# Attention shift, late normalisation, own sums and weight rounding rearranged in a hybrid encoder block

### Which function is being tuned?

```python
D_MODEL, SEQ, N_META, N_HEADS, HEAD_DIM, D_FF = 1024, 2048, 16, 8, 64, 2688   # all float32
z = rmsnorm(h, norm1_g) @ w_in                # q, k, v, 8 gate logits, pooling input u
# forgetting attention, s <= t, F = cumsum(log_sigmoid(f_logit)):
p = softmax(where(causal, q @ k.T / sqrt(64) + F[t] - F[s], NEG_BIG)); a = p @ v
# pooling: trailing mean over 2, 4, 8, 16 frames minus the frame, a map per group, a scale
h = h + concat([a, pool]) @ w_out
up = causal_dwconv(rmsnorm(h, norm2_g) @ w_up, conv_w, conv_b)   # 3 taps
h = h + (silu(up[..., :D_FF]) * up[..., D_FF:]) @ w_down
return rmsnorm(h, normf_g)[:, N_META:]
```

### What does the change do?

Eight parts. (1) One running maximum per head instead of two that alternate and are merged. (2) The shift is spread by three matmuls whose stationary operand is the column of maxima broadcast, against minus the identity; the diagonal on VectorE goes, and so does one of three row operations. (3) Each head's weighted values go straight to `cat32` one head later, its sums to a row of their own, and three of the four normalisations move into head 7, where reciprocals of heads 0 to 5 are ready. (4) The sums of squares of the own frames are added by VectorE. (5) The other sums' matmuls stand elsewhere in TensorE's order (STATS_AFTER, and inside the last own unit). (6) The remainders of the last two v weights move from GpSimd to VectorE, and those of two early MLP weights to behind the second norm. (7) In an MLP step ScalarE rounds two of the three weights ahead of silu and the first of the next step behind it. (8) Maxima, turn, spread, copies and early out weights have new places in the heads.

```diff
...
+STATS_AFTER = {0: 3, BLOCKS - 2: 2}
...
-OUT_EARLY = {3: (AT["pool", 0], AT["out", 0]), 5: (AT["out", 1], AT["out", 2])}
+OUT_EARLY = {3: AT["pool", 0], 4: AT["out", 0], 5: AT["out", 1], 6: AT["out", 2]}
...
-    return (i < FIRST or i >= LATE) and STREAM[i] not in (("v", 2), ("v", 3))
+    return i < FIRST or i >= LATE
...
-MAX_HALVES = [[x for x in range(NS) if 1 + x * 21 // NS == half] for half in range(2 * NS)]
-TURN_AT, SPREAD_AT = 12, 14
+MAX_HALVES = [[x for x in range(NS) if 3 + x * 18 // NS == half] for half in range(2 * NS)]
+TURN_AT, SPREAD_AT = 11, 13
 WSUM_TILE = 15
-COPY_AT = {0: (1, 4), 1: (2, 4), 2: (4, 1), 3: (4, 4), 4: (6, 1), 5: (6, 4), 6: (7, 4)}
-INV_AT = {0: (3, NS - 1), 1: (5, NS - 1), 2: (7, 1)}
-RECIP_AT = [6, 8, 10, 13, 15, 16]
-RECIPS = len(RECIP_AT)
+COPY_TILE = 4
+RECIP_AT = [(4, 12), (4, 14), (4, 15), (5, 12), (5, 14), (5, 15), (6, 12), (6, 14), (6, 15), (7, 0), (7, 1), (7, 2)]
+RECIPS = len(RECIP_AT) // 2
+NORM_TILE = {1: 0, 2: 1, 4: 2}
...
+LOWS_BY_MIX = 6
...
-            add_squares(own_sq, UN, 0)
+            pool.wait_ge(add_done, 3)
             add_squares(x_sq, block_cols(0)[1], 1)
-            split_lo(AT["v", 2])
-            split_lo(AT["v", 3])
...
             def copy_o(h):
                 rows = head_rows(h)[0]
-                row = 64 + 32 * (h % 2)
+                row = sum_row(h)
                 act.wait_ge(pv_done, NS * (h + 1))
-                if h >= 2:
-                    act.wait_ge(norm_done, h // 2)
-                else:
-                    act.wait_ge(sums_set, 1)
-                nc.scalar.activation(o_sb[rows, :], o_ps[h % 2][0:HD, 0:QN], ACT.Copy).then_inc(o_copied, 1)
-                nc.scalar.activation(sums[row:row + 1, :], o_ps[h % 2][HD:VD, 0:QN], ACT.Copy).then_inc(o_copied, 1)
+                act.wait_ge(sums_set, 1)
+                nc.scalar.activation(cat32[rows, h // 2, :], o_ps[h % 2][0:HD, 0:QN], ACT.Copy).then_inc(o_copied, 1)
+                nc.scalar.activation(sums[row:row + 1, h // 4, :], o_ps[h % 2][HD:VD, 0:QN], ACT.Copy) \
+                    .then_inc(o_copied, 1)
...
+                early = 2 if b in STATS_AFTER else 0
+                values_out(b, part=range(early))
                 root(rstd[:, xs(b + 1)[0]], b + 2)
-                values_out(b)
+                values_out(b, part=range(early, 6))
...
-                    for done in COPY_AT:
-                        if COPY_AT[done] == (h, n):
-                            copy_o(done)
-                    if h + 1 in OUT_EARLY and n in (8, 10):
-                        split_hi(OUT_EARLY[h + 1][(n - 8) // 2])
+                    if h and n == COPY_TILE:
+                        copy_o(h - 1)
+                    if h + 2 in OUT_EARLY and n == 14:
+                        split_hi(OUT_EARLY[h + 2])
...
+            for i in step_splits(0)[:1]:
+                split_hi(i)
             for j in range(FT):
-                ahead = step_splits(j)
-                for i in ahead[:1]:
+                for i in step_splits(j)[1:]:
                     split_hi(i)
                 s = j % 2
                 act.wait_ge(conv_done[0], j + 1)
                 nc.scalar.activation(cv[0][s][:, :], cv[0][s][:, :], ACT.Silu).then_inc(silu_done, 1)
-                for i in ahead[1:]:
+                for i in step_splits(j + 1)[:1] if j + 1 < FT else []:
                     split_hi(i)
                 act.wait_ge(prod_done, j + 1)
...
             def maxima(h, x):
-                n, r = MAX_ORDER[x], run[h % 2][x % 2]
+                n, r = MAX_ORDER[x], run[h % 2]
                 c0, key_gate = first_query(n), gate8[:, n, h:h + 1]
                 dve.wait_ge(max_done, NS * h + x + 1)
                 ps = max_ps[(NS * h + x) % 3]
-                if x < 2:
-                    if h >= 2 and x == 0:
+                if x == 0:
+                    if h >= 2:
                         dve.wait_ge(turn_done, h - 1)
                     nc.vector.tensor_scalar(r[:, :], ps[:, 0:QN], key_gate, None, ALU.add).then_inc(max_read, 1)
                 else:
-                    dve.wait_ge(max_read, NS * h + x - 1)
+                    dve.wait_ge(max_read, NS * h + x)
                     nc.vector.scalar_tensor_tensor(r[:, c0:QN], ps[:, c0:QN], key_gate, r[:, c0:QN], ALU.add, ALU.max) \
                         .then_inc(max_read, 1)
-                if x == NS - 1:
-                    both = run[h % 2]
-                    dve.wait_ge(max_read, NS * (h + 1))
-                    nc.vector.tensor_tensor(both[0][:, :], both[0][:, :], both[1][:, :], ALU.max).then_inc(run_done, 1)
             def tops(h):
                 dve.wait_ge(turn_done, h + 1)
                 nc.vector.tensor_reduce(top[:, 0:3], turn_ps[:, 0:3 * P].rearrange("p (t c) -> p t c", t=3), AX_X,
                                         ALU.max).then_inc(top_done, 1)
-                dve.wait_ge(top_done, h + 1)
-                nc.vector.tensor_tensor(diag[:, 0:2 * P].rearrange("p (t c) -> p t c", t=2),
-                                        ident[:, :].rearrange("p (t c) -> p t c", t=1).to_broadcast([P, 2, P]),
-                                        top[:, 0:2].rearrange("p (t c) -> p t c", c=1).to_broadcast([P, 2, P]),
-                                        ALU.mult).then_inc(diag_done, 1)
-                nc.vector.tensor_scalar(diag[:, 2 * P:QN], ident[:, P - REST:P], top[:, 2:3], None, ALU.mult) \
-                    .then_inc(diag_done, 1)
             def shifts(h):
                 _, hi, lo = head_rows(h)
                 dve.wait_ge(spread_done, h + 1)
-                nc.vector.tensor_copy(shift_hi[lo:lo + 1, :], turn_ps[lo:lo + 1, 0:QN]).then_inc(shift_step, 1)
                 nc.vector.tensor_copy(Q2[hi:hi + 1, h, :], turn_ps[hi:hi + 1, 0:QN]).then_inc(shift_done, 1)
-                dve.wait_ge(shift_step, h + 1)
-                nc.vector.tensor_tensor(Q2[lo:lo + 1, h, :], turn_ps[lo:lo + 1, 0:QN],
-                                        shift_hi[lo:lo + 1, :].bitcast(F32), ALU.subtract).then_inc(shift_done, 1)
-            def reciprocals(p, x, n=1):
-                dve.wait_ge(o_copied, 4 * (p + 1))
-                part = slice(x * QN // RECIPS, (x + n) * QN // RECIPS)
-                nc.vector.reciprocal(sums[64:P, part], sums[64:P, part]).then_inc(recip_done, n)
+                dve.wait_ge(shift_done, 2 * h + 1)
+                nc.vector.tensor_tensor(Q2[lo:lo + 1, h, :], turn_ps[hi:hi + 1, 0:QN],
+                                        Q2[hi:hi + 1, h, :].bitcast(F32), ALU.subtract).then_inc(shift_done, 1)
+            def reciprocals(x):
+                part = slice(x % RECIPS * QN // RECIPS, (x % RECIPS + 1) * QN // RECIPS)
+                if x < RECIPS:
+                    dve.wait_ge(o_copied, 2 * 4)
+                    nc.vector.reciprocal(sums[:, 0, part], sums[:, 0, part]).then_inc(recip_done, 1)
+                else:
+                    dve.wait_ge(o_copied, 2 * 6)
+                    nc.vector.reciprocal(sums[0:64, 1, part], sums[0:64, 1, part]).then_inc(recip_done, 1)
+            def last_reciprocals():
+                dve.wait_ge(o_copied, 2 * HEADS)
+                nc.vector.reciprocal(sums[64:P, 1, :], sums[64:P, 1, :]).then_inc(recip_done, 1)
             def normalise(p):
                 dve.wait_ge(sums_spread, p + 1)
-                nc.vector.tensor_tensor(cat32[:, p, :], o_sb[:, :], turn_ps[:, 0:QN], ALU.mult).then_inc(norm_done, 1)
+                nc.vector.tensor_tensor(cat32[:, p, :], cat32[:, p, :], turn_ps[:, 0:QN], ALU.mult).then_inc(norm_done, 1)
...
-            for i in range(AT["q", 1], AT["u", 2]):
+            split_lo(AT["q", 1])
+            split_lo(AT["q", 2])
+            dve.wait_ge(sq_done, 1)
+            for step, left in enumerate((4, 2, 1)):
+                if step:
+                    dve.wait_ge(add_done, step)
+                nc.vector.tensor_tensor(own_sq[:, 0:left, :], own_sq[:, 0:left, :], own_sq[:, left:2 * left, :],
+                                        ALU.add).then_inc(add_done, 1)
+            for i in range(AT["q", 3], AT["u", 2]):
...
+                    for i in range(AT["v", 1], FIRST):
+                        split_lo(i)
...
-                split_lo(LATE + 2 + m)
+                if m < LOWS_BY_MIX:
+                    split_lo(LATE + 2 + m)
                 if m >= 2:
                     add_square(m - 1)
             add_square(KT - 1)
-            for i in range(LATE + 2 + KT, AT["gate", 0] + AHEAD):
-                split_lo(i)
+            split_lo(LATE + 2 + LOWS_BY_MIX)
...
+                if j == 0:
+                    split_lo(AT["gate", 2])
+                    split_lo(AT["value", 2])
...
+                    if u == OWN_UNITS - 1 and k == KT // 2:
+                        stats(x_sq, block_cols(0)[1], 1)
...
-                    if b + 1 < BLOCKS and (t, e) == (block_tiles(b)[0], 1):
+                    if b + 1 < BLOCKS and v - units_before(b) == STATS_AFTER.get(b, 1):
...
```

(124 more changed lines are left out.)

7 lines of the change are left out of this document (removed).

### What did one profiled run look like?

One profiled execution on the slowest core, in us unless ns is written; L12 is line 12 of the kernel. 1 busy time (PEld: TensorE's weight loads), 2 busy tenths in 40 slices (PEclk: granted clock), 3 DMA queues, 4 the chain that ended last, 5 costly groups with the idle time before them and its releaser, 6 DMA issues.

```text
span 596.8 us, 10498 instructions; the slowest of 8 cores (591.4 to 596.8 us)
## 1 busy us (share of the span) xinstructions
PE 551.9 (92%) x4088; PEld 522.0 (87%) x4088; DVE 387.0 (65%) x725; ACT 283.3 (47%) x544; POOL 120.3 (20%) x87
## 2 busy tenths in 40 slices
PE   1989899999999899999888989989999999999984
PEld 1989799999999899888777878989899999999973
DVE  3896715324324625766857674677888889888984
ACT  6654342251351564277765667564334443444333
POOL 0432744220220411335526330000000000000000
PEclk9989899999999999999998999998999999999997
DMA  8935202102012000111411142664445665566511
GB/s 222 306 99 175 71 2 71 51 21 71 7 65 90 2 1 35 37 37 40 112 28 36 37 121 79 181 207 153 146 146 176 191 192 180 176 181 193 181 45 71
DMA packets 24017, 63.22 MB, mean 106 GB/s; under 512 B 1824, under 2 KB 11168, under 8 KB 23328
## 3 DMA queue, kind: packets, MB, share of 16 engines
q1 hardware_dynamic: 23968, 62.55, 35.0%
HBM read 57.27 MB, written 1.05 MB: 98 GB/s over the span
## 4 chain that ended last, share of the span: by engine, by line
PE 46%; DVE 26%; issue 8%; ACT 7%; POOL 2%; DMA 1%; DVEq 0%; ACTq 0%
PE bank L1304 15%; PE bank L1234 14%; DVE cv L1174 7%; PE bank L1386 6%; DVE slot_v_lo L875 5%; DVE slot_k_lo L875 4%; DVE cv L1171 3%; PE bank L1376 2%; PE bank L1335 2%; ACT slot_v_hi L643 2%; PE bank L1377 2%; ACT slot_k_hi L643 2%; POOL x_sq L518 2%; DVE cv L1195 1%; DVE up L1161 1%
## 5 line engine op out<-in xcount | busy, mean ns | idle before, releaser
L1304 PE MATMUL bank<-WV_hi,xT_hi 128*128 128x260 f32 x272 | 79.1, 291 | 0.9 <-POOL WV_lo L509 0.9
L718 ACT ACTIVATE prob<-bank,gate 128x260 f32<-128x260 f32 (+3 forms) x136 | 56.1, 425 | 47.3 <-PE bank L1377 27.3
L1304 PE MATMUL bank<-WV_hi,xT_lo 128*128 128x260 f32 x272 | 77.7, 286 | 0.0
L1304 PE MATMUL bank<-WV_lo,xT_hi 128*128 128x260 f32 x272 | 77.4, 285 | 0.0
L1234 PE MATMUL bank<-xT_hi,WK_hi 128*128 128x256 f32 (+1 forms) x256 | 73.1, 286 | 0.0
L1234 PE MATMUL bank<-xT_lo,WK_hi 128*128 128x256 f32 (+1 forms) x256 | 72.3, 282 | 0.0
L1234 PE MATMUL bank<-xT_hi,WK_lo 128*128 128x256 f32 (+1 forms) x256 | 72.0, 281 | 0.0
L1386 PE MATMUL bank<-prob,V 128*65 128x260 f32 (+3 forms) x272 | 69.4, 339 | 2.2 <-ACT sums L731 2.2
L518 POOL TENSOR_TENSOR x_sq<-x_sq 128x1024 f32<-128x1024 f32 (+5 forms) x24 | 36.3, 1514 | 104.4 <-ACT x_sq L649 103.2
L1304 PEld LDWEIGHTS bank<-WV_hi,xT_hi 128*128 128x128 f32 x272 | 51.9, 191 | 1.2 <-POOL WV_lo L509 1.0
L1304 PEld LDWEIGHTS bank<-WV_lo,xT_hi 128*128 128x128 f32 x272 | 51.9, 191 | 0.2
(11 more groups left out here) (208 smaller groups left out, 1622.0 us busy)
## 6 DMA issues: line engine op xcount, KB each, us to landing
raw_late<-in_w_gate SPq DMA_DIRECT2D x21, 512.0 KB, 3.6
raw_late<-in_w_value SPq DMA_DIRECT2D x21, 512.0 KB, 4.8
raw_late<-in_w_down SPq DMA_DIRECT2D x21, 512.0 KB, 3.5
x_raw<-in_xb SPq DMA_DIRECT2D x7, 1024.0 KB, 5.7
K<-K SPq DMA_DIRECT2D x8, 516.0 KB, 4.2
raw_late<-in_w_out SPq DMA_DIRECT2D x5, 512.0 KB, 6.3
raw_first<-in_w_v SPq DMA_DIRECT2D x3, 520.0 KB, 6.5
raw_first<-in_w_q SPq DMA_DIRECT2D x3, 512.0 KB, 11.4
```

The lines of the kernel that those rows point to most:

```text
L718: nc.scalar.activation(prob[s % PROBS][:, c0:QN], score_ps[s % 3][:, c0:QN], ACT.Exp, scale=SCALE, bias=gate[:, n, h:h + 1]).then_inc(exp_ ...
L1304: mm = nc.tensor.matmul(v_ps[v % 4][:, 0:VH], xT.part(a)[:, k, f0:f0 + P], WV.part(c)[:, w0:w0 + VH], start=k == 0 and y == 0, stop=k == K ...
```

### How fast was the old version?

| | |
|---|---|
| median of three runs | 594.43 us |
| lowest run | 593.82 us |
| profiled execution, its own time | 598.51 us |
| span of its slowest core (core 2) | 596.8 us |
| spans of the other seven cores | 591.4 to 592.7 us |
| busy share of TensorE, VectorE, ScalarE, GpSimd | 92, 65, 47, 20% |
| granted clock, core 2 / median of each die | 0.979 / 0.986 and 0.988 |
| own units and the stream of blocks | about 15 to 250 us |
| attention | about 250 to 370 us |
| out-projection; MLP; last norm | 370 to 404; to 588; to the end |

### Did it help?

Change in run time: -3.0%.

The changed kernel takes 577.48 us (median) against 594.7 us before on the same chip, a ratio of 0.9702 with a 95% interval of 0.9661 to 0.9742: about 3% faster. Of each kernel's executions those in which the cores of one die ran at a lower granted clock are left out of ratios and comparisons (638.02 us before and 599.4 us after; without them the medians are 594.43 and 577.24 us).

The account below looks back on a forecast made before the run. TensorE was taken to set the time nearly everywhere, so only its idle or low-clock stretches could gain: 7 + 3 + 2 + 3 + 0.5 - 2.5 - 2 = 11 us, giving 583.5 us, between 577 and 590.

Parts of the forecast that it names:

- three of those waits: TensorE's counted waits: 5.0 us for attention's diagonal, 4.5 us for sums of squares, 2.4 us before the second norm.
- MLP, the step that failed: MLP: TensorE has almost no idle time, so rounding weights ahead of silu gains only 0.5 us.
- 2 for the norm: Before the second norm: TensorE's 2.4 us wait loses two splits ahead of it, a gain of 2 us.
- Sums of squares, 3 us forecast: Three TensorE waits for GpSimd, 4.5 us: VectorE adding the first and later places for the others save 3 us.
- Attention, 7 us forecast before costs: Attention: of TensorE's 10.7 us idle, 4 us would be left, a gain of 7 us.
- The cost charged for the denser, dependent maxima: Attention heads: 17 maxima in nine dependent tile steps, with the spread's extra weight loads, cost 2.5 us.
- Clock, 3 us forecast: Stretches at clock 0.89 and 0.83 lose 1.7 and 3.4 us along with idle time; 3 us come back.
- The charge of 2 us for waits that only move: Place not named: 2 us deducted from the gain for waits that move instead of going.
- The way to the other side: Attention: maxima chain lags TensorE, seven turns each wait 2 us longer, clock falls; 599 us, no separate chance given.

### Why was the prediction wrong?

The direction was right, and so was the plan to count what TensorE waits for, but the size was too small: 11 us were forecast, 17.2 were measured (594.43 to 577.24 us). The largest chance, 0.55, stood for a time within 2% of the kernel before. The main cause of the gain is that TensorE's waits in three stages that do not depend on each other went nearly all: on the slowest core, start left out, 23.9 us of waits became 2.8, and the span fell by 21.4 us. The forecast had counted three of those waits, 11.9 us in all. With only the attention parts of the change the kernel took 588.36 us, with only the projection parts 590.21, with only the MLP parts 589.81, each against 594.74. Averaged over all executions compared, the three alone take 14.6 us off the median core's span and the whole change 18.1; most of the rest, an estimated 3 us, is granted clock, which came back only with all of them.

- **MLP, the step that failed.** "In the MLP TensorE has almost no idle time, so rounding ahead of silu is worth 0.5", with 2 for the norm; the MLP became 7.3 us shorter. With ScalarE's old rounding order put back into the changed kernel, the time was 581.84 us in place of 577.24, the median core's span 5.2 us longer, and in the profiled execution the MLP took 189.9 us in place of 183.9. The busy time in the steady middle, 139.73 of 140 us, could not show it, since the step is 8.60 us with either order. With the old order the loop of VectorE and ScalarE took 8.58 us a step, as long as TensorE's, so VectorE never caught up: its last remainder came 7.3 to 8.6 us after TensorE's last up product, against 3.8 with the new order. Part of the cost is waiting, 1.8 to 3.1 us at the end; part is granted clock, 0.91 over 20 us at the start of the MLP on six of eight cores and lower at the end on five. The row for it was in the kernel before, a single wait of TensorE of 3.3 us for the last hidden remainder, and the forecast passed over it, as over the chain that ended last, of which TensorE made up 46% and VectorE 26%. In the middle, the waits of the other engines turn round. Before, VectorE waited for ScalarE's roundings and never for TensorE:

```profile
ACT cv L839 <- DVE cv L1174: 45.2, 17, 2.7
ACT hid_hi L846 <- DVE cv L1195: 42.5, 18, 3.2
DVE slot_v_lo L875 <- ACT slot_v_hi L643: 9.1, 11, 1.1
DVE slot_k_lo L875 <- ACT slot_k_hi L643: 6.9, 9, 0.8
```

  After, it waits for TensorE, as an engine does that keeps up (waits in the steady MLP of one core of the changed kernel):

```profile
DVE up L1166 <- PE bank L1242: 11.4, 14, 1.9
```

- **Sums of squares, 3 us forecast.** Own units and values (the projection of the core's own frames, and the stream of blocks up to the last value) became 6.9 us shorter in the median core, 5 to 7 by the other kernels with and without these parts. The waits of 4.5 us for the sums went whole, and with them 0.9 us for a v remainder and the low clock of 0.89 that stood on the slowest core at 60 to 75 us. Also not priced: while GpSimd added the own squares, VectorE's remainders took 2.35 us each in place of 1.2, so that taking 2.68 us of additions over cost VectorE little (rows in the last section). Which of the projection parts gave how much was not measured.
- **Attention, 7 us forecast before costs.** Right that the idle time would go; 10.1 of 10.7 us went. Keys, attention and out-projection gained 5.6. The cost charged for the denser, dependent maxima was 2.5 us, and it is real: with two running maxima that take turns the changed kernel's attention takes 111.7 us in place of 113.9. It does not show as waiting, because TensorE's products for the maxima stand as far apart as VectorE's maxima, 0.59 us: busy time in attention rose from 109.3 us to 113.3 while the stretch became shorter. The Trainium skill, on the page "Perfetto Trace Analysis", section "Identifying the Most-Contended Engine", warns that the busy share of matmuls is a poor measure of how close TensorE is to its limit, since its instructions are pipelined. This trace agrees: attention, with TensorE busy for 113.3 of 113.9 us, still became 2.2 us shorter with two maxima. With the diagonal on VectorE put back, attention took 116.1 us, so of the old waits of 5.0 us for it 2.2 were the diagonal itself. A further 1.9 us only moved: head 7, into which three normalisations went, grew from 12.5 to 14.5 us.
- **Clock, 3 us forecast.** The clock did come back with the waits, and more of it than was counted. The slowest core was granted 0.979 before and 0.992 after. The share not granted times the span, an estimate, is 12.5 us before and 4.6 after on that core, and 6.6 and 1.9 on the median core: 7.9 and 4.7 us back, which the times of the stages already hold. Where the low clock stays, so do long waits: 0.89 at 30 to 45 us beside a wait of 2.5 us, and 0.91 at 400 to 420 near one of 1.9. With the projection parts alone, the diagonal's waits and a stretch of 0.83 stayed in attention; with the whole change both were gone. With the attention, the projection or the MLP parts alone the median core was granted 0.989, 0.987 and 0.992, against 0.989 before and 0.997 with all.
- **The charge of 2 us for waits that only move.** It was about the size of what came: TensorE's wait for the first scaled product of the MLP grew from 0.2 to 1.9 us.
- **The way to the other side**, a maxima chain that holds up each turn, did not happen: the changed kernel has no wait at the turn on its slowest core. VectorE had lost the merge, the diagonal, one row operation and the reciprocals between the maxima; it was 82.8 us busy in attention before and 70.4 after.

No term alone carries the result out of the range; 577 us needed 6.5 more than was forecast. The MLP gave 4.8 more (7.3 where 2.5 stood) and own units and values 2 to 4 more (5 to 7 where 3 stood), both with their share of the clock in them.

### What carries over to other kernels?

When one engine sets the pace, add up every wait of it over the whole span, the single ones at stage ends too, and expect a change that removes them stage by stage to give about their sum. Some of it may come only when all are gone, with the granted clock: here an estimated 3 us. A steady step of unchanged length says nothing of how far a helper engine trails; look at whom the helper waits for, and at the first and last step. When a stage that an edit does not touch changes its time, look at the granted clock there, core by core. Where an operation depends on its own last result, price its spacing, not its duration: two accumulators that take turns can be worth their merge (2.2 us here).

### What was not expected of the hardware?

VectorE's maxima on 128 x 260 floats, each of which needs the result of the one before, started 0.59 us apart; with two running maxima that take turns they started 0.40 us apart, less than the 0.49 us that one is recorded to last in both kernels.

VectorE took twice as long beside GpSimd. In the kernel before, it took 7.06 us for three weight remainders while GpSimd added squares:

```profile
17.72 7.06 DVE L875 TENSOR_TENSOR slot_own_lo<-raw_first,slot_own_hi 128x1024 fp32r<-128x1024 f32 x3 [1.77 <-ACT slot_own_hi L643]
```

```profile
16.82 6.87 POOL L518 TENSOR_TENSOR own_sq<-own_sq 128x1168 f32<-128x1168 f32 x3 [14.50 <-ACT own_sq L649]
```

In the changed kernel it did those additions itself and then two remainders in 2.35 us:

```profile
18.18 2.68 DVE L1009 TENSOR_TENSOR own_sq<-own_sq 128x1168 f32<-128x1168 f32 x3 [0.82 <-ACT own_sq L648]
20.77 2.35 DVE L875 TENSOR_TENSOR slot_own_lo<-raw_first,slot_own_hi 128x1024 fp32r<-128x1024 f32 x2
```

The same additions took GpSimd 6.87 us, beside VectorE, and VectorE 2.68. The Trainium skill, page "SBUF — State Buffer", section "Who interferes with whom", says that a VectorE instruction with two inputs in SBUF contends with a GpSimd instruction that reads SBUF, over one pair of ports that the two share and only one of them holds at a time. These rows agree: each of VectorE's three remainders ended 1.1 us after the GpSimd addition beside it had ended, and one alone takes 1.2.
